# Attention of a two-layer hybrid block: the turned exponentials become the stationary fp32 operand

## The chip, the cores and the metric

The kernel runs on one core of a Trainium2 chip. The metric is device time in microseconds (us), the median of repeated runs. Engines are named as the profile names them: PE (TensorE), PEld (its loads of the stationary operand), DVE (VectorE), ACT (ScalarE), POOL (GpSimd), SP (SyncE).

## The reference

Two layers; each has four mixers of 256 columns side by side, an output projection and an MLP. The change concerns two of the mixers, both attention over 1024 tokens with four heads and values 64 wide. `mla` is causal attention; `nsa` adds three attentions over the same queries (compressed keys, selected blocks, a sliding window), each with its own softmax and a gate. With 16 blocks and `NSA_TOPN = 16`, every block is selected.

```python
def causal_block_attention(q, k, v):
    ...
        s = jnp.einsum('bqhd,bkhd->bhqk', qi, k).astype(jnp.float32)
        s = jnp.where(kpos[None, :] <= qpos[:, None], s, NEG_INF)
        p = jax.nn.softmax(s, axis=-1).astype(v.dtype)
        return jnp.einsum('bhqk,bkhd->bqhd', p, v)
...
        # nsa, per block of 128 queries
        o_c = jnp.einsum('bhqn,bnd->bqhd', p_c.astype(v_cmp.dtype), v_cmp)
        o_s = jnp.einsum('bhqk,bqkd->bqhd', p_s, v_sel)
        o_w = jnp.einsum('bhqk,bkd->bqhd', p_w, v_w)
        return gi[..., 0:1] * o_c + gi[..., 1:2] * o_s + gi[..., 2:3] * o_w
```

## The kernel before

The program is `embed`, then per layer `mixers` (projections, state space, retention), `attention` and `dense` (output projection, MLP). `attention` has two blocks, each closed by a barrier over all engines. The first makes queries, keys and values. The second, the attention stage, is what the change rewrites; the value rows that the first block leaves for it change too.

Work of the stage is cut three ways. A *group* is one sum that is normalised together: eight groups of MLA (two query tiles of 128 by two heads), then for each of eight query tiles the three groups of NSA (selected, window, compressed; four heads each), 32 groups in all. A *unit* is what fits half of the score bank `S` (1024 columns); there are 74. A *piece* is 128 queries of one head by one key tile (64 keys for the compressed branch); four pieces are a *chunk*; a layer has 440 pieces in 114 chunks.

Each unit passes through four steps: `scores` on PE into `S`; `maximum` on DVE; `exponent` on ACT into `E`, queries on the partitions, with the denominator from the activation's accumulator; then, chunk by chunk, `turn` on PE (L2738) transposes E into one of two banks of `ET`, keys on the partitions. Matrix products run on fp32r operands, so every fp32 operand is split into a high and a low part: ACT copies the turned chunk to `eh` (`highs`, L2832), DVE subtracts it from the bank to get `el` (`lows`, L2892). `values` on PE then multiplies: the value tile is the stationary operand, 128 columns of high and low parts against `eh` (L2766), its 64 high columns against `el` (L2767), the exponentials streaming by 128 columns a piece. The sums so come out with queries along the columns, high and low halves of the values on different partitions.

They have to be turned back. ACT copies a group's bank to `sumT` (`copy_out`, L2838), PE turns it in four transposes (L2730), DVE inverts the denominator, adds the two halves (`total`, L2903) and multiplies factor and gate (`write`, L2900 to L2907), and POOL applies the factor and adds the three branches (`finish`, L2620 to L2625).

All orders are written out by hand: `items` is the list of turns and back-turns, `at_step` says which of them stand in the step of which unit. In step n, PE issues the scores of unit n ahead of the step's second item (or its only one), and after item x the values of item x - 2 (`LAG`). DVE takes the maximum of unit n, and ACT the exponential of unit n - 1, ahead of the step's third item or its last one. PE turns a unit's chunks two steps after its scores. Within the MLA groups of the last tiles the compression of the NSA keys runs as well (L2783, plain fp32), from weights that SP brings in eight pieces into three slots.

Of the kernel before, what the change touches and what calls it, by code (L numbers as in the profile page):

```python
# [26 lines left out]
P = 128  # L27
# [6 lines left out]
H = 4  # L34
# [2170 lines left out]
UNIT_LAG, LAG, RING, KEPT = 2, 2, 3, 4  # L2205


def attention(nc, l, proj, proj_T, tok, tab, w, ahead, late, ident, y, rr):
# [11 lines left out]
    with ExitStack() as c:  # L2220
# [15 lines left out]
        vm, v = sbr("vm", [P, NT, H, 2 * HD]), [sbr("v0", [NK, 2 * HD]), sbr("v1", [P, NT, 2 * HD]), sbr("v2", [P, NT, 2 * HD])]  # L2236
        gates, peT = sb("gates", [P, NT, H, NB]), sb("peT", [P, 2, CMP_LEN // 2])
        with ExitStack() as c1:
# [16 lines left out]
            s = c1.enter_context(phase(nc, "c_loaded0", "c_loaded1", "rope_loaded", "loaded", "pe_loaded", "pe_turned", "pe_copied", "up_ready", "q_out", "k_out", "v_high", "v_out", "k_products", "k_rotated",  # L2255
# [5 lines left out]
            with nc.Block() as block:  # L2261
# [11 lines left out]
                def _(pool):  # L2273
# [19 lines left out]

                    key_products()
# [48 lines left out]
                def _(act):  # L2343
                    def take(t):
# [3 lines left out]
                        act.activation(vm[:, t, :, 0:HD], pkv(t)[:, :, NOPE:NOPE + HD], ACT.Copy, scale=rr[:, t, 1:2]).then_inc(s.v_high, 1)  # L2348
# [14 lines left out]
                def _(dve):  # L2363
                    def values(t):
                        dve.wait_ge(s.v_high, t + 1)
                        dve.scalar_tensor_tensor(vm[:, t, :, HD:2 * HD], pkv(t)[:, :, NOPE:NOPE + HD], rr[:, t, 1:2], vm[:, t, :, 0:HD].bitcast(F32),
                                                 ALU.mult, ALU.subtract).then_inc(s.v_out, 1)

# [101 lines left out]
        items, due = [], []  # L2470
        for k in range(C):
            while due and due[0][0] <= len(items):
                items.append(("back", due.pop(0)[1]))
            items.append(("turn", k))
            if k == C - 1 or at_of[k + 1][0] != at_of[k][0]:
                due.append((len(items) - 1 + LAG + 3, at_of[k][0]))
        while due:
            items.append(("back", due.pop(0)[1]) if due[0][0] <= len(items) else ("rest", None))
        X = len(items)
        nth = np.cumsum([0] + [kind != "rest" for kind, _ in items]).tolist()  # L2480
        at_item = {item: x for x, item in enumerate(items)}
        first_chunk = [min(k for k in range(C) if at_of[k][0] == g) for g in range(len(groups))]
        last_chunk = [max(k for k in range(C) if at_of[k][0] == g) for g in range(len(groups))]
        first_item = [at_item["turn", k] for k in first_chunk]
# [32 lines left out]
        with ExitStack() as c1:  # L2517
# [30 lines left out]
            with nc.Block() as block:  # L2548
# [47 lines left out]
                def _(pool):  # L2596
# [47 lines left out]
                    for g in range(3):  # L2644
                        finish(g)
# [355 lines left out]
```

## Time and profile before

| | us |
|---|---|
| median of 3 runs | 2820.01 |
| lowest and highest | 2817.73, 2821.63 |
| span of the profiled execution, first to last instruction | 2814.0 |
| PE, DVE, ACT, POOL busy in it | 2649.3, 1898.8, 1266.8, 309.6 |
| attention stage, layer 0 and layer 1 | 415 to 668, 1802 to 2068 |

The profile has one execution and gives its span; the time around the span, 6 us to the median, is outside any engine's instructions. Times in rows are microseconds from the span's start. Matmuls overlap in the array, so a matmul's duration holds its depth, and the distance between two starts tells what it costs in a stream.

### The profile page before, as it was taken

To read this page: it belongs to the slowest core of one execution; us is meant where nothing else is said; L and a number is where in the kernel's file an instruction comes from. 1 tells how busy PE (TensorE), PEld (TensorE's weight loads), DVE (VectorE), ACT (ScalarE), POOL (GpSimd) and SP (SyncE) were. 2 spreads that over 40 slices of the span, in tenths; PEclk is the share of its full clock that TensorE was granted. 3 is DMA by queue.
4 is the path that set the end of the run, shared out by engine and by line. 5 is a ranking of instruction groups with operands and counts; after the bars stand their busy time and mean duration, and the time that the engine had idled before them with its cause. 6 is when DMAs were issued, how large, how long until landed. Compare 5 with 4: busy or idle time off the path is not lost. (4 is left out here: it accounts for less than half of the span.)

```text
span 2814.0 us, 39302 instructions
## 1 busy us (share of the span) xinstructions
PE 2649.3 (94%) x14644; PEld 2266.6 (81%) x14644; DVE 1898.8 (67%) x2978; ACT 1266.8 (45%) x2311; POOL 309.6 (11%) x304
## 2 busy tenths in 40 slices
PE   5999989888989999999999999897989899999998
PEld 5899868777867887888888998686878688878886
DVE  5654546676787776686956454566767877768778
ACT  3332236665355555433423222556643555543332
POOL 3121223111000000000012122221110000000001
PEclk9999999999999999999999999999999999999999
DMA  4223323102325455997721232430032354479865
GB/s 166 71 68 87 99 78 92 45 1 83 99 69 172 141 158 174 379 322 253 247 79 46 78 101 89 102 90 1 1 120 88 100 164 142 147 251 370 291 227 210
DMA packets 256707, 387.11 MB, mean 138 GB/s; under 512 B 40776, under 2 KB 129288, under 8 KB 256520
## 3 DMA queue, kind: packets, MB, share of 16 engines
q1 hardware_dynamic: 256520, 384.61, 42.3%
q8 instruction: 119, 1.95, 0.3%
q14 instruction: 68, 0.56, 0.1%
HBM read 287.73 MB, written 96.83 MB: 137 GB/s over the span
## 5 line engine op out<-in xcount | busy, mean ns | idle before, releaser
L2892 DVE TENSOR_TENSOR att_el<-att_ET,att_eh 128x512 fp32r<-128x512 f32 (+1 forms) x228 | 152.5, 671 | 117.8 <-ACT att_eh L2832 116.7
L657 POOL TENSOR_TENSOR norm_rstd<-norm_var,norm_power 128x1 f32<-128x1 f32 x32 | 29.3, 914 | 1461.4 <-DVE norm_var L616 1461.4
L2832 ACT ACTIVATE att_eh<-att_ET 128x512 fp32r<-128x512 f32 (+1 forms) x228 | 132.9, 584 | 122.4 <-PE att_ET L2738 61.3
L1642 PE MATMUL mix_acc<-mix_whi,x_hi 128*128 128x256 f32 (+1 forms) x640 | 185.4, 290 | 0.0
L1017 PE MATMUL dense_tr<-mlp_w,mlp_a 128*128 128x512 f32 x448 | 175.1, 391 | 6.1 <-DVE mlp_w L1317 6.1
L1644 PE MATMUL mix_acc<-mix_whi,x_lo 128*128 128x256 f32 (+1 forms) x640 | 180.0, 281 | 0.0
L1643 PE MATMUL mix_acc<-mix_wlo,x_hi 128*128 128x256 f32 (+1 forms) x640 | 179.9, 281 | 0.0
L2738 PE MATMUL att_ET<-ident,att_E 128*128 128x128 f32 (+1 forms) x880 | 140.0, 283 | 37.0 <-ACT att_E L2823 22.4
L1019 PE MATMUL dense_tr<-mlp_w,mlp_a 128*128 128x512 f32 x448 | 174.3, 389 | 0.0
L1018 PE MATMUL dense_tr<-mlp_w,mlp_a 128*128 128x512 f32 x448 | 174.3, 389 | 0.0
L1017 PE MATMUL dense_acc<-mlp_w,mlp_a 128*128 128x512 f32 x448 | 174.3, 389 | 0.0
L1018 PE MATMUL dense_acc<-mlp_w,mlp_a 128*128 128x512 f32 x448 | 174.3, 389 | 0.0
L1019 PE MATMUL dense_acc<-mlp_w,mlp_a 128*128 128x512 f32 x448 | 174.3, 389 | 0.0
L2823 ACT ACTIVATE att_E<-att_S,att_negm 128x64 f32<-128x64 f32 (+8 forms) x256 | 154.9, 614 | 36.6 <-DVE att_negm L2885 30.8
L1125 ACT ACTIVATE mlp_a<-mlp_a_raw 128x1024 fp32r<-128x1024 f32 x72 | 76.3, 1060 | 185.8 <-PE dense_tr L1019 165.6
L2885 DVE TENSOR_REDUCE att_negm<-att_S 128x1 f32<-128x640 f32 (+12 forms) x160 | 136.3, 858 | 30.6 <-PE att_S L2717 29.3
L2738 PEld LDWEIGHTS att_ET<-ident,att_E 128*128 128x128 f32 (+1 forms) x880 | 97.0, 142 | 52.1 <-DVE att_el L2892 35.5
L1315 DVE TENSOR_TENSOR mlp_a<-mlp_a_raw,mlp_a 128x1024 fp32r<-128x1024 f32 x72 | 88.1, 1223 | 68.2 <-ACT mlp_a L1125 68.1
L1607 POOL TENSOR_TENSOR mix_wlo<-ahead,mix_whi 128x2048 fp32r<-128x2048 f32 (+2 forms) x22 | 94.5, 4296 | 258.1 <-ACT mix_whi L1824 258.1
L1643 PEld LDWEIGHTS mix_acc<-mix_wlo,x_hi 128*128 128x128 f32 x640 | 122.8, 192 | 0.1
L1642 PEld LDWEIGHTS mix_acc<-mix_whi,x_hi 128*128 128x128 f32 x640 | 122.7, 192 | 0.1
L1644 PEld LDWEIGHTS mix_acc<-mix_whi,x_lo 128*128 128x128 f32 x640 | 122.6, 192 | 0.0
(434 smaller groups left out, 7786.0 us busy)
## 6 DMA issues: line engine op xcount, KB each, us to landing
mlp_w_raw<-w_mlp SPq DMA_DIRECT2D x124, 512.0 KB, 6.5
blocks<-h SPq DMA_DIRECT2D x32, 1792.0 KB, 8.8
mlp_a_raw<-blocks SPq DMA_DIRECT2D x72, 512.0 KB, 5.0
mlp_raw<-w_mlp SPq DMA_DIRECT2D x66, 512.0 KB, 6.2
ahead<-w_in SPq DMA_DIRECT2D x20, 1024.0 KB, 6.7
mlp_temp<-blocks SPq DMA_DIRECT2D x38, 512.0 KB, 5.0
residual<-h SPq DMA_DIRECT2D x32, 512.0 KB, 4.8
h<-residual SPq DMA_DIRECT2D x32, 512.0 KB, 7.1
```

The costliest lines, as they stand in the source:

```text
L1017: pe.matmul(out, ah, wh, start=(ch == 0 and k == 0), stop=False, skip_group_check=True)
L1018: pe.matmul(out, ah, wl, start=False, stop=False, skip_group_check=True)
L1019: mm = pe.matmul(out, al, wh, start=False, stop=(ch == CH - 1 and k == 1), skip_group_check=True)
L1607: pool.tensor_tensor(wlo[g][:, :, 0:n], raw[:, :, 0:n], whi[g][:, :, 0:n].bitcast(F32), ALU.subtract).then_inc(s.wlo_ready, 1)
L1642: pe.matmul(out, xh, whi[b][:, k, 0:n], start=(k == 0), stop=False)
L1643: pe.matmul(out, xh, wlo[b][:, k, 0:n], start=False, stop=False)
L1644: mm = pe.matmul(out, xl, whi[b][:, k, 0:n], start=False, stop=(k == KT - 1))
L2738: mm = pe.transpose(ET[0:kw, o % 2, j * P:(j + 1) * P], E[:, p.unit % KEPT, at:at + kw], ident[:])
L2823: e = act.activation(E[:, n % KEPT, here], S[:, n % 2, here], ACT.Exp, bias=negm[:, n, r:r + 1], accum_out=den[:, d, h:h + 1])
L2832: act.activation(eh[0:kw, k % RING, cols], ET[0:kw, nth[x] % 2, cols], ACT.Copy).then_inc(s.high_ready, 1)
L2885: dve.tensor_reduce(negm[:, n, first:len(q.rows):step], view[:, first:len(q.rows):step, 0:width], AX.X, ALU.max, negate=True).then_inc(s.m ...
L2892: dve.tensor_tensor(el[0:kw, k % RING, cols], ET[0:kw, nth[x] % 2, cols], eh[0:kw, k % RING, cols].bitcast(F32), ALU.subtract).then_inc(s. ...
```

## The change

- The turned chunk is copied whole, in fp32, to `et` (a ring of four), even chunks by ACT (`copy_even`), odd ones by DVE (`copy_odd`). `highs` and `lows` are gone.
- `values` takes a piece of `et` as the stationary operand and streams 65 columns past it: 64 values in plain fp32 and a column of ones. One matmul per piece. Sums come out with queries on the partitions, the denominator in column 64.
- The back-turns, `sumT`, `den` and the accumulator reads are gone; items are the turns alone. `write` on DVE inverts the denominator in the sums' bank, multiplies the gate, and multiplies the sums into the result or into `total`; POOL only adds (`add`).
- Values `vm`, `vt`, `v0` are held unsplit, with two columns of ones that POOL sets at the head of the first block; the DVE step that made the low part of `vm` is gone, so is POOL's split of `vt`, which is now loaded in place by two DMAs.
- `own_turn` places ACT's exponential behind the first even copy from the step's second item on, and DVE's maximum behind the first odd copy from the third, or else at the step's last item.

```diff
-UNIT_LAG, LAG, RING, KEPT = 2, 2, 3, 4
+UNIT_LAG, LAG, RING, KEPT = 2, 2, 4, 4
+HV = HD + 2
...
-        vm, v = sbr("vm", [P, NT, H, 2 * HD]), [sbr("v0", [NK, 2 * HD]), sbr("v1", [P, NT, 2 * HD]), sbr("v2", [P, NT, 2 * HD])]
+        vm, v0, vt = sb("vm", [P, NT, H, HV]), sb("v0", [NK, HV]), sb("vt", [P, 2, NT, HV])
...
+                    pool.memset(vm[:, :, :, HD:HV].rearrange("p t h n -> p (t h) n"), 1.0).then_inc(s.ones_set, 1)
...
-                            values(t)
...
+        X = C + LAG
...
+        own_turn = lambda n, m, parity: next((x for x in at_step[n][min(m, len(at_step[n]) - 1):] if x % 2 == parity), at_step[n][-1])
+        written_at = [[g for g in range(len(groups)) if last_chunk[g] + LAG + 1 == x] for x in range(X + 1)]
...
-                        if piece == 2:
-                            sp.wait_ge(s.v_low, 2)
...
-                    sp.dma_start(raw_t[:], tokens(tok, 0, 2 * HD)).then_inc(s.t_loaded, 16)
+                    for b in range(2):
+                        sp.dma_start(vt[:, b, :, 0:HD], tokens(tok, b * HD, (b + 1) * HD)).then_inc(s.t_loaded, 16)
...
+                    def turn(k):
+                        if k >= 2:
+                            pe.wait_ge((s.even_copied, s.odd_copied)[k % 2], k // 2)
...
+                        pe.wait_ge((s.even_copied, s.odd_copied)[k % 2], k // 2 + 1)
                         if k == first_chunk[g]:
                             if g >= 2:
-                                pe.wait_ge(s.copied, g - 1)
+                                pe.wait_ge(s.written, g - 1)
...
-                            pe.matmul(out[:, g % 2, cols], value, eh[0:kw, r, j * P:z * P], start=first, stop=False, skip_group_check=True)
-                            mm = pe.matmul(out[0:HD, g % 2, cols], value[:, 0:HD], el[0:kw, r, j * P:z * P], start=False, stop=last, skip_group_check=True)
+                            mm = pe.matmul(sums(g)[:, column, 0:HD + 1], et[0:kw, k % RING, j * P:(j + 1) * P], value, start=first, stop=last,
+                                           skip_group_check=True)
...
-                            e = act.activation(E[:, n % KEPT, here], S[:, n % 2, here], ACT.Exp, bias=negm[:, n, r:r + 1], accum_out=den[:, d, h:h + 1])
+                            e = act.activation(E[:, n % KEPT, here], S[:, n % 2, here], ACT.Exp, bias=negm[:, n, r:r + 1])
...
+                        act.activation(et[0:kw, k % RING, cols], ET[0:kw, 0, cols], ACT.Copy).then_inc(s.even_copied, 1)
...
+                        dve.tensor_copy(et[0:kw, k % RING, cols], ET[0:kw, 1, cols]).then_inc(s.odd_copied, 1)
...
+                        dve.wait_ge(s.valued, last_chunk[g] + 1)
+                        dve.reciprocal(factor[:, g, :], sums(g)[:, :, HD]).then_inc(s.inverted, 1)
+                        dve.wait_ge(s.inverted, g + 1)
...
+                        dve.tensor_tensor(dest, sums(g)[:, :, 0:HD], factor[:, g, :].unsqueeze(2).to_broadcast([P, 4, HD]), ALU.mult).then_inc(s.written, 1)
```

PE at the end of the stage, before: the last turns, the value matmuls in pairs, and the back-turns of the last groups (the last row is eight transposes of two groups).

```order
L2730 MATMUL att_ET<-ident,att_sumT 128x128 x4
L2766 MATMUL att_out<-att_eh,att_v 128x256
L2767 MATMUL att_out<-att_el,att_v 64x256
...
L2738 MATMUL att_ET<-ident,att_E 64x128 x4
...
L2766 MATMUL att_out<-att_eh,att_v 128x512
L2767 MATMUL att_out<-att_el,att_v 64x512
L2730 MATMUL att_ET<-ident,att_sumT 128x128 x8
```

The same place on PE after.

```order
L2687 MATMUL att_ET<-ident,att_E 128x128 x4
L2710 MATMUL att_out<-att_vt,att_et 128x65 x4
L2687 MATMUL att_ET<-ident,att_E 64x128 x4
L2710 MATMUL att_out<-att_vt,att_et 128x65 x12
L2710 MATMUL att_out<-att_v,att_et 128x65 x4
```

The back-turns have left the queue, and the value matmuls of the last chunks stand behind one another with nothing after them.

ACT at the same end, before: high parts, the last exponentials (four rows of 64), and the copies of sums.

```order
L2832 ACTIVATE att_eh<-att_ET 128x512
L2823 ACTIVATE att_E,att_den<-att_S,att_negm 128x64 x4
L2832 ACTIVATE att_eh<-att_ET 128x512
L2838 ACTIVATE att_sumT<-att_out 128x512
L2832 ACTIVATE att_eh<-att_ET 128x512 x2
L2832 ACTIVATE att_eh<-att_ET 64x512
L2838 ACTIVATE att_sumT<-att_out 128x512 x2
```

ACT there after.

```order
L2775 ACTIVATE att_et<-att_ET 128x512
L2767 ACTIVATE att_E<-att_S,att_negm 128x640 x2
L2775 ACTIVATE att_et<-att_ET 128x512
L2767 ACTIVATE att_E<-att_S,att_negm 128x64 x4
L2775 ACTIVATE att_et<-att_ET 128x512
```

Half of the copies have gone to DVE, so two exponentials can stand in a row, and no copy of sums is left.

DVE at the same end, before: low parts, one maximum, one `write`.

```order
L2885 TENSOR_REDUCE att_negm<-att_S 128x4
L2892 TENSOR_TENSOR att_el<-att_ET,att_eh 128x512 x4
L2900 RECIPROCAL att_factor<-att_den 128x4
L2903 TENSOR_REDUCE att_total<-att_ET 128x256
L2907 TENSOR_TENSOR att_factor<-att_factor,att_gates 128x4
L2892 TENSOR_TENSOR att_el<-att_ET,att_eh 64x512
```

DVE there after.

```order
L2820 TENSOR_REDUCE att_negm<-att_S 128x4
L2835 RECIPROCAL att_factor<-att_out 128x4
L2844 TENSOR_TENSOR att_factor<-att_factor,att_gates 128x4
L2852 TENSOR_TENSOR h<-att_out,att_factor 128x256
L2828 COPY att_et<-att_ET 128x512
L2828 COPY att_et<-att_ET 64x512
```

`write` now reads the sums' bank itself and stands ahead of the odd copies.

## Rows read from the trace of the kernel before

**Rows 1.** The page: the span, and TensorE's busy time, share and count.

```profile
span 2814.0 us, 39302 instructions
PE 2649.3 (94%) x14644; PEld 2266.6 (81%) x14644; DVE 1898.8 (67%) x2978; ACT 1266.8 (45%) x2311; POOL 309.6 (11%) x304
```

**Rows 2.** Windows: length, busy us (and count) per engine, granted clock, DMA share, GB/s.

```profile
415.00:668.00 253.00, 224.61 (x1600) 200.55 (x1601) 168.10 (x281) 164.33 (x410) 54.45 (x77) 0.96 0.17 43
1802.00:2068.00 266.00, 231.78 (x1644) 205.78 (x1644) 174.01 (x295) 170.25 (x427) 57.44 (x80) 0.95 0.17 41
415.00:480.00 65.00, 58.55 (x385) 53.54 (x386) 43.76 (x67) 42.42 (x101) 24.65 (x30) 0.89 0.40 93
480.00:505.00 25.00, 25.00 (x205) 24.36 (x204) 10.49 (x15) 9.25 (x17) 5.11 (x9) 1.00 0.35 106
```

**Rows 3.** Lines, whole run, TensorE: count, busy, mean ns, idle before, who ended it.

```profile
L2738 PE MATMUL att_ET<-ident,att_E 128*128 128x128 f32 (+1 forms) x880 | 140.0, 283 | 37.0 <-ACT att_E L2823 22.4 <-DVE att_el L2892 14.2
...
L2712 PE MATMUL att_S<-att_k,att_q 128*128 128x512 f32 (+3 forms) x384 | 94.5, 359 | 8.3 <-ACT att_E L2823 7.8
L2766 PE MATMUL att_out<-att_eh,att_v 128*128 128x256 f32 (+2 forms) x268 | 87.5, 346 | 4.3 <-ACT att_sumT L2838 3.4 <-DVE att_el L2892 0.9
...
L2730 PE MATMUL att_ET<-ident,att_sumT 128*128 128x128 f32 x256 | 43.2, 294 | 11.4 <-DVE att_el L2892 8.0 <-DVE att_total L2903 3.2
```

**Rows 4.** Timeline of TensorE, sparse part: start, us, line, operands, count.

```profile
570.52 0.62 PE L2738 MATMUL att_ET<-ident,att_E 128*128 128x128 f32 x4
...
571.22 0.28 PE L2766 MATMUL att_out<-att_eh,att_v 128*128 128x256 f32 x1
571.34 0.28 PE L2767 MATMUL att_out<-att_el,att_v 128*64 128x256 f32 x1
571.46 0.60 PE L2730 MATMUL att_ET<-ident,att_sumT 128*128 128x128 f32 x4
```

**Rows 5.** Timeline of TensorE in the compression (plain fp32).

```profile
499.23 2.03 PE L2783 MATMUL att_out<-att_u,ahead 128*128 128x63 f32 x16
501.08 0.62 PE L2738 MATMUL att_ET<-ident,att_E 128*128 128x128 f32 x4
```

**Rows 6.** Lines, whole run, ScalarE and VectorE.

```profile
L2892 DVE TENSOR_TENSOR att_el<-att_ET,att_eh 128x512 fp32r<-128x512 f32 (+1 forms) x228 | 152.5, 671 | 117.8 <-ACT att_eh L2832 116.7
L2832 ACT ACTIVATE att_eh<-att_ET 128x512 fp32r<-128x512 f32 (+1 forms) x228 | 132.9, 584 | 122.4 <-PE att_ET L2738 61.3 <-PE att_out L2767 60.4
...
L2823 ACT ACTIVATION_READ_ACCUMULATOR att_E<-att_S,att_negm 128x1 f32 x256 | 52.3, 204 | 0.0
L2903 DVE TENSOR_REDUCE att_total<-att_ET 128x256 f32<-128x512 f32 x64 | 42.2, 660 | 0.0
L2838 ACT ACTIVATE att_sumT<-att_out 128x512 f32<-128x512 f32 x64 | 38.4, 600 | 26.9 <-PE att_ET L2730 24.5 <-PE att_out L2767 2.3
...
L2366 DVE SCALAR_TENSOR_TENSOR att_vm<-att_up,rr_lat,att_vm 128x256 fp32r<-128x256 f32 x16 | 7.7, 482 | 27.5 <-ACT att_vm L2348 27.5
```

**Rows 7.** Lines of GpSimd in the block ahead of the stage, layer 0.

```profile
L2282 POOL TENSOR_TENSOR att_kp<-att_kr,att_rope 128x128 f32<-128x128 f32 x1 | 0.5, 458 | 11.3 <-DMA att_kr<-projections_tok 11.3
```

**Rows 8.** Timeline: two waits of TensorE; idle time before and releaser in brackets.

```profile
579.57 0.63 ACT L2850 ACTIVATE att_q<-att_raw 64x512 fp32r<-64x512 f32 x1
580.22 0.79 ACT L2823 ACTIVATE att_E<-att_S,att_negm 128x640 f32<-128x640 f32 x1
...
581.25 0.63 PE L2738 MATMUL att_ET<-ident,att_E 128*128 128x128 f32 x4 [1.53 <-ACT att_E L2823]
...
2057.01 0.66 PE L2738 MATMUL att_ET<-ident,att_E 128*128 128x128 f32 x4 [0.54 <-DVE att_el L2892]
```

**Rows 9.** Timeline: the end of the stage, layer 1.

```profile
2061.97 0.39 PE L2767 MATMUL att_out<-att_el,att_v 64*64 64x512 f32 x1
...
2066.23 0.72 POOL L2625 TENSOR_TENSOR h<-h,att_total 128x256 f32<-128x256 f32 x1
2067.95 2.37 PE L723 MATMUL dense_tr<-ident,h 128*128 128x128 f32 x10 [3.53 <-PEq L123]
```

More of the change, by code:

```diff
@@ L2465, in attention @@
         C = len(chunks)
[L2470 to L2481, printed above, removed]
+        X = C + LAG
         first_chunk = [min(k for k in range(C) if at_of[k][0] == g) for g in range(len(groups))]
         last_chunk = [max(k for k in range(C) if at_of[k][0] == g) for g in range(len(groups))]
-        first_item = [at_item["turn", k] for k in first_chunk]
-        last_item = [at_item["turn", k] for k in last_chunk]
         item_step, step = [], 0
-        for kind, k in items:
-            step = max(step, at_of[k][1]) if kind == "turn" else step
+        for x in range(X):
+            step = max(step, at_of[x][1]) if x < C else step
             item_step.append(step)
@@ L2668, in _ @@
                     pool.tensor_copy(k1[0][HD:P, 0:NCMP], k1[0][0:HD, 0:NCMP]).then_inc(s.cmp_copied, 1)
-                    pool.wait_ge(s.cmp_copied, 1)
-                    for g in range(6, len(groups)):
-                        finish(g)
+                    for m in range(len(added)):
+                        add(m)
                 @block.tensor
@@ L2776, in compress @@
                             pe.wait_ge(s.u_ready, 4)
[L2777 removed]
+                            pe.wait_ge(s.written, 6)
                         for at in range(2):
@@ L2790, in compressed_out @@
                         pe.wait_ge(s.small_loaded, 64)
-                        pe.wait_ge(s.copied, 7)
+                        pe.wait_ge(s.written, 7)
                         for a in range(2):
@@ L2803, in _ @@
                                 scores(n)
-                            turn(x)
-                            if valued_after(x) is not None:
-                                values(valued_after(x))
+                            if x < C:
+                                turn(x)
+                            if x >= LAG:
+                                values(x - LAG)
                             for piece in range(PARTS):
@@ L2855, in _ @@
                         for k in at_step[n]:
-                            if 1 <= n <= U and k == behind(n, 2):
+                            if k < C and k % 2 == 0:
+                                copy_even(k)
+                            if 1 <= n <= U and k == own_turn(n, 1, 0):
                                 exponent(n - 1)
-                            if items[k][0] == "turn":
-                                highs(k)
-                            for g in copied_after[k]:
-                                copy_out(g)
                             if KEYS0 <= k < KEYS0 + 4:
@@ L2895, in write @@
[L2895 to L2907 removed]
+                        dve.wait_ge(s.turned, k + 1)
@@ L2917, in _ @@
                         for k in at_step[n]:
-                            if n < U and k == behind(n, 2):
+                            for g in written_at[k]:
+                                write(g)
+                            if k < C and k % 2:
+                                copy_odd(k)
+                            if n < U and k == own_turn(n, 2, 1):
                                 maximum(n)
-                            if items[k][0] == "turn":
-                                lows(k)
-                            if items[k][0] == "back":
-                                write(k)
                             if k == TOK0 + 1:
```

197 lines of the change are left out of this document (68 added, 129 removed).

## Prediction, made before the changed kernel was run

> **What bounds the kernel now.** I read the page's busy part first: TensorE is busy for 2649.3 of 2814.0 us [rows 1], so the program is TensorE's queue with short holes in it. What the attention stage is worth has to be read there, in the two stretches that run the changed code, one per layer: 253 us and 266 us long, TensorE busy for 224.6 and 231.8 of them, VectorE for about 168 and 174, ScalarE for about 164 and 170, and a mean granted clock of 0.96 and 0.95 [rows 2]. So inside the stage too TensorE is the fullest engine, with two kinds of loss: holes (about 60 us over both layers) and time at the lower clock.
>
> The lines view says what ended the holes [rows 3]. Turns of E (L2738) waited 22.4 us for ScalarE's exponentials and 14.2 us for VectorE's low parts; turns of the sums back (L2730) 8.0 us for low parts and 3.2 us for the reduction `total`; the value matmuls (L2766) 3.4 us for ScalarE's copy `sumT` and 0.9 us for low parts; scores (L2712) 7.8 us for exponentials. Two families then: about 30 us behind exponentials, and 14.2 + 8.0 + 0.9 + 3.4 + 3.2 = 29.7 us behind the splitting of the turned tile and the way back of the sums. The change touches the second family, and TensorE's work.
>
> **TensorE's own work, part by part.** The busy figures contain pipeline depth, so I price by spacing of starts.
>
> *Turning the sums back goes.* All 256 matmuls of L2730 [rows 3] vanish, since with the exponentials stationary the sums come out with queries on the partitions. Four of them span 0.60 us and one lasts about 0.273, so they start (0.60 - 0.273) / 3 = 0.109 us apart [rows 4]: 256 x 0.109 = 28 us of pure issue. Nothing hides it: it stands in the busiest engine's queue.
>
> *Value matmuls change form.* Today a piece of 128 queries is streamed twice, high and low part, mostly two pieces to a pair of matmuls. The second pair in [rows 4] starts at 571.22 and the next work at 571.46: 0.24 us for two pieces, 0.12 a piece. The new one has 128 stationary columns of plain fp32 and streams 65. The trace has nearly this shape: the compression (L2783), plain fp32, 128 by 128 stationary, 63 columns streamed. Sixteen of them start from 499.23 on and the next work at 501.08, so 0.116 us each [rows 5]. There are 880 pieces, as many as turns of E [rows 3]: 880 x 0.116 = 102 us after, against 880 x 0.12 = 106 before. I take 0, since two more columns stream; the bounds are -10 (the spacing of a turn, 0.109) and +5 (0.126, a hundredth of a us over the row for the two further columns).
>
> One rule of the skill speaks against exactly this edit. The Trainium skill, "FP8 and Floating Point Precision", section "TensorE Precision Notes", has true fp32 as four passes through the array. Streaming alone would then be, as an estimate from that page, 4 x 65 columns at 2.4 GHz = 0.108 us, under the 0.116 of the row, and the sum would stand; only if every pass had its own load of the stationary tile would it change, and that is a rival below. The measured 63-column row, which holds everything that such a matmul costs, is what I go by.
>
> **The chain around it.** Now a turned tile goes to ScalarE (`highs`, 584 ns mean), then to VectorE (`lows`, 671 ns), and only then may its bank be turned into again [rows 6]. After, it is copied once, even chunks by ScalarE, odd ones by VectorE; a bank is free after one of the two. A VectorE copy of this size is not in the trace; its nearest rows are the subtraction at 671 and the reduction at 660 ns [rows 6], and I take 0.67 us, with half of that as the lower bound. So the release of a bank comes about 0.6 us earlier. A hole at such a wait is like the 0.54 us ahead of the turn at 2057.01 [rows 8]: most close. ScalarE sheds 114 of 228 copies (67 us), 256 reads of the accumulator (52.3 us), which go because the column of ones makes the denominator, and 64 copies of sums (38.4 us) [rows 6]. VectorE sheds 152.5 us of `lows`, takes on 114 x 0.67 = 76, and swaps 64 reductions of 660 ns for 64 products of half as many elements (0.33 to 0.66 us). GpSimd loses one product per group. All of these are off the path while TensorE is full; what they buy is shorter queues ahead of the copies.
>
> New waits: VectorE's `write` now waits for the last value matmul of a group and stands ahead of the next odd copy and of the next maximum. It runs about a us (reciprocal, gate, product) while TensorE turns the next chunk and streams another, 0.9 us by [rows 4], so the copy behind it is late by little. TensorE's first value matmul of a group waits for `write` two groups back in place of `copy_out`; where groups have one chunk (the first two tiles) that can bite. Of the 29.7 us I therefore let 22 go and 8 stay under new names. Bounds: 0 stay, 20 stay.
>
> **The exponentials' waits stay.** They come from the order of work, not from the split: at 579.57 ScalarE is still copying queries, the exponential comes at 580.22, and TensorE's turn at 581.25 had stood still for 1.53 us [rows 8]. ScalarE gets lighter, and at half the steps no copy stands ahead of the exponential; on the other hand TensorE reaches the wait sooner, for it lost 28 us of filler. I set these against each other and take 0, bounds -15 and +25.
>
> **End of the stage.** The last value matmul starts at 2061.97 and lasts 0.39, the next stage's first turn starts at 2067.95 [rows 9]: 5.6 us for copy, turn back, reduce, gate, product, add and barrier. After, reduce and turn are gone: reciprocal, gate, product (together about 1 us), the add of 0.72 and the 1.0 us that the barrier takes after the add's end at 2066.95, so 2.8 us. That is 2.8 us less per layer, 5.6 in all.
>
> **Clock.** A mean of 0.96 and 0.95 between levels of 1.2 and 2.4 GHz is 20 and 27 us at the lower one, worth up to 23 us. The stretches with holes have it (0.89 between 415 and 480), the dense compression does not (1.00 from 480 to 505) [rows 2]. Fewer holes should bring some back: I take -3, bounds -12 and 0.
>
> By the Trainium skill, "TensorE: Matmul & The Clock Gate", section "Part 4: PE-mode transpose", transposes do not count as TensorE activity in the way other matmuls do. What the change removes are transposes, so by that rule dips would rather become fewer, and the term would lie towards -12; the dips that the rows show could as well come from the holes.
>
> **Ahead of the stage,** VectorE loses 16 instructions of 482 ns that made the values' low part (L2366) [rows 6] while the up-projections run: 0 to -7.7 us, and I take -1, a choice that no row settles. GpSimd's four new memsets stand there ahead of its first product, which waited 11.3 us for its data in any case [rows 7]; that wait hides them, and without it they would cost GpSimd about a us. SP issues the values' load as two DMAs in place of one, for groups that come after all eight dense ones, and the third weight piece no longer waits for GpSimd's split of the values: 0 for both.
>
> **Sum.** -28 + 0 - 22 + 0 - 5.6 - 3 - 1 = -59.6 us. The profiled span goes from 2814 to about 2754; 6 us lie between that span and the median of 2820.0, and they are not touched. The forecast is 2760 us.
>
> **Rivals.**
>
> *The exponential chain takes over.* TensorE's freed time becomes waiting for exponentials. For: 30 us of such waits exist already, and steps with a single chunk have little between one unit's turns and the next unit's scores. Against: ScalarE is 157 us lighter and VectorE some 76. It costs the upper bound of that term, +25, and some of the 8: 2785 to 2805, 2792 in the middle.
>
> *Nearly all holes close.* The other 8 us go, exponentials come 15 us sooner, the clock gives back 9 more: 2728.
>
> *Slower: the clock falls.* The value matmuls stream a quarter of the columns they did in the same time. If TensorE were granted the lower clock for much of the stage, all its work there would stretch. Today's work is 519 x 0.955 = 496 us at full clock, 436 after the 60 us; at a mean of 0.75 that is 581, which is 62 longer than today: 2882. It decides below a mean of 436 / 519 = 0.84. Against: 1.00 over the compression, which is of this shape.
>
> *Slower still: each of four passes loads its own stationary tile*, so that a value matmul costs 4 x 0.116. That adds 880 x 0.348 = 306 us: about 3066. The compression's row excludes it unless it holds for another reason there; it is the case in which the change does not do what it says.
>
> **How the numbers follow.** Chances: forecast (2742 to 2779) 0.60, nearly all holes 0.13, exponential chain 0.16, clock 0.06, four loads 0.02, nothing left of the gain 0.03. The range takes in both neighbours: down to 2725, which is the forecast less the 8 and the 15 us of holes and 12 of value matmuls and clock together, and up to 2793, the forecast with the exponentials' bound of 25 and 8 more. About 0.2% (6 us) is what a measurement of this kernel can tell from no change. Faster by more than that 0.89, within 0.03, slower 0.08.
>
> **What would show it.** In the profile after: value matmuls 880 strong, starting 0.116 us apart; no turn of sums; TensorE's holes behind copies of the turned tile together under 10 us, those behind exponentials near 30; the tail from last value matmul to next stage under 3.5 us; a granted clock of 0.95 or better in both stretches. Wrong it would be if the value matmuls start over 0.13 us apart, if holes behind exponentials pass 50 us, or if the clock in these stretches falls.

## The result, and the profile after

The changed kernel is slower: 2860.32 us (median, 2848.95 to 2872.97), against 2820.82 us for the kernel before. The ratio is 1.0142, with a 95% interval of 1.0112 to 1.0172. The forecast was 2760 us with a range that ended at 2793, so it missed by 100 us and on the wrong side. One of the four executions of the run with half of the streamed columns, 3070.42 us, was in a slower state and is left out of its time and ratio below.

The four runs do not scatter at random: the granted clock of TensorE was 0.982 in the shortest, 0.977 and 0.976 in the two next and 0.973 in the longest. The profiled one is the shortest, 2848.95 us. Its span is 2847.0 us, so about 2 us lie outside the span, and most of the 6 us that were put there for the kernel before are the distance of its profiled execution from the median.

The page after, for [rows 1]:

```profile
span 2847.0 us, 39798 instructions
PE 2704.6 (95%) x15292; PEld 2346.1 (82%) x15292; DVE 1801.0 (63%) x2846; ACT 1151.9 (40%) x1877; POOL 261.7 (9%) x238
```

ScalarE lost 115 us and VectorE 98, where the prediction had 157 and some 76, and GpSimd lost 48. TensorE, the engine that bounds the kernel, did not lose 28 us: it gained 55 us and 648 instructions. The lines of TensorE, whole run, for [rows 3]:

```profile
L2687 PE MATMUL att_ET<-ident,att_E 128*128 128x128 f32 (+1 forms) x880 | 141.4, 284 | 28.2 <-ACT att_E L2767 28.2
L2710 PE MATMUL att_out<-att_vt,att_et 128*128 128x65 f32 x1056 | 137.5, 276 | 0.0
L2671 PE MATMUL att_S<-att_k,att_q 128*128 128x512 f32 (+3 forms) x384 | 97.9, 369 | 10.9 <-ACT att_E L2767 10.7
L2710 PE MATMUL att_out<-att_vm,att_et 128*128 128x65 f32 x576 | 73.2, 268 | 0.0
```

The reader is to see two things. First the counts: with the compressed branch's 128, line L2710 is there 1056 + 576 + 128 = 1760 times. The code has 880 such matmuls, one to a turn of E. Second the releasers: no hole is left behind the splitting of the turned tile or the way back, and the holes behind the exponentials have grown. The windows of both stages, the beginning and the part with the compression, for [rows 2]:

```profile
411.40:696.40 285.00, 259.13 (x1976) 245.94 (x1977) 130.66 (x237) 112.40 (x210) 33.69 (x46) 0.95 0.15 39
1816.00:2099.80 283.80, 257.54 (x1976) 244.34 (x1977) 130.67 (x237) 112.42 (x209) 33.67 (x46) 0.95 0.16 39
411.40:476.00 64.60, 60.19 (x419) 56.59 (x419) 29.66 (x52) 28.60 (x50) 19.57 (x24) 0.92 0.41 93
476.00:504.00 28.00, 26.62 (x219) 26.02 (x219) 8.51 (x12) 8.31 (x12) 2.24 (x4) 1.00 0.30 95
```

From the first score to the next block's first turn, the stages now take 285.1 and 283.9 us, against 266.5 and 267.2 before: 35 us more in sum. The rest of the program is 2 us shorter: the first stage begins at 411.4 instead of 415.7, and half of those 4.3 us are lost again behind it. Of the 4.3 us, 3.3 are there before the up-projections start (381.0 in place of 384.3), ahead of all that the change touches.

**Where the 35 us come from.** Every stretch of both stages goes here to the matmul that starts it, up to the start of the next one; where TensorE stood idle in between, it goes to what ended the hole. Worked out from the starts in the traces, in us (the last two columns are the experiments e11 and e12, below):

```
                                     before   after     e11     e12
turns of E and value matmuls          210.9   291.5   285.8   191.5
turns of the sums back                 27.1     0       0       0
scores, masks                         171.8   177.9   173.9   170.9
compression                            30.5    31.0    31.0    31.0
holes behind exponentials              42.9    62.2     8.4    33.4
holes behind splitting, way back       42.8     0       0       2.2
stage's end and start                   7.6     6.3     6.9     7.9
sum                                   533.6   568.9   505.9   436.8
```

The planned savings are there in full: 27 and 43 us. Turns and value matmuls took 81 back (turns 16, from 89 to 105, and value matmuls 64, from 122 to 186), exponentials 19 and scores 6. (A hole counts from the last start here, so it is larger than the idle time in the lines view: behind exponentials the idle time alone is 31.3 us before and 46.4 after.)

**Two matmuls in place of one.** One chunk of four tiles in the timeline of the changed kernel, which answers [rows 4] and [rows 8]:

```profile
599.62 0.81 DVE L2820 TENSOR_REDUCE att_negm<-att_S 128x1 f32<-128x640 f32 x1
...
600.64 0.66 PE L2687 MATMUL att_ET<-ident,att_E 128*128 128x128 f32 x4
...
601.02 0.97 PEld L2710 LDWEIGHTS att_out<-att_vt,att_et 128*128 128x128 f32 x8
601.13 1.00 PE L2710 MATMUL att_out<-att_vt,att_et 128*128 128x65 f32 x8
601.33 0.60 ACT L2775 ACTIVATE att_et<-att_ET 128x512 f32<-128x512 f32 x1 [3.30 <-PE att_ET L2687]
601.82 0.79 ACT L2767 ACTIVATE att_E<-att_S,att_negm 128x640 f32<-128x640 f32 x1
...
602.66 0.97 PE L2671 MATMUL att_S<-att_k,att_q 128*128 128x512 f32 x4 [0.53 <-ACT att_E L2767]
```

Four tiles are turned by four matmuls, but their values take eight, each with a load of 128 columns of its own. Their median spacing at full clock is 0.112 us. So a plain fp32 matmul costs 0.22 us here, and 1760 x 0.112 = 197 us in all.

[Rows 5] showed the same thing and I did not see it: the compression has 64 matmuls per layer in the code, 128 in both, and the trace has 256. The "x16" of that row were eight matmuls. The changed kernel's rows agree:

```profile
L2726 PE MATMUL att_out<-att_u,ahead 128*128 128x63 f32 x192 | 24.4, 298 | 0.0
...
L2726 PE MATMUL att_out<-att_u,att_w 128*128 128x63 f32 x64 | 8.3, 298 | 0.0
```

The rule that the prediction cited from the Trainium skill, "FP8 and Floating Point Precision", section "TensorE Precision Notes", of four passes for true fp32, is borne out by another plain fp32 line, the up-projection with 384 streamed columns:

```profile
384.74 0.81 PE L2318 MATMUL att_up<-ahead 128*128 128x384 f32 x2
385.38 0.81 PE L2319 MATMUL att_up<-ahead 128*128 128x384 f32 x2
```

Two records start 0.64 us ahead of the next line, 0.32 each, which is 2 cycles a column at 2.4 GHz. L2318 is issued 16 times in the code, once for each tile of each layer, and is there 32 times. Two records to a matmul make four cycles a column, as four passes would.

**The exponentials.** In the chunk above the maximum ends at 600.43, so the exponential could start. ScalarE stands idle until 601.33, waiting for the turn of the chunk, copies it, and only then starts the exponential at 601.82; the scores behind it wait 0.53 us. The lines of ScalarE and VectorE, for [rows 6], tell it for the whole run:

```profile
L2767 ACT ACTIVATE att_E<-att_S,att_negm 128x64 f32<-128x64 f32 (+8 forms) x256 | 142.5, 614 | 35.3 <-DVE att_negm L2820 28.2 <-PE att_ET L2687 6.7
L2775 ACT ACTIVATE att_et<-att_ET 128x512 f32<-128x512 f32 (+1 forms) x114 | 68.0, 597 | 289.3 <-PE att_ET L2687 289.3
```

```profile
L2828 DVE COPY att_et<-att_ET 128x512 f32<-128x512 f32 (+2 forms) x114 | 74.4, 653 | 178.9 <-PE att_ET L2687 178.6
L2852 DVE TENSOR_TENSOR att_total<-att_out,att_factor 128x256 f32<-128x256 f32 x32 | 13.6, 425 | 1.1
```

ScalarE stood idle for 289.3 us ahead of its copies, waiting for turns, and only 28.2 us ahead of exponentials, waiting for maxima: the copy takes its place in the queue first and waits there.

**The end of the stage**, for [rows 9], in the first layer:

```profile
692.42 1.10 PE L2710 MATMUL att_out<-att_v,att_et 64*128 64x65 f32 x8
...
694.72 0.72 POOL L2603 TENSOR_TENSOR h<-h,att_total 128x256 f32<-128x256 f32 x1 [0.56 <-DVE att_total L2852]
...
696.42 1.30 PE L723 MATMUL dense_tr<-ident,h 128*128 128x128 f32 x5 [2.90 <-PEq L123]
```

From 693.52 to 696.42 are 2.9 us, where it was 5.6.

### The profile page after: what moved, and what is told of

It is laid out like the page before. It is cut to its first block and busy times, and to the rows that moved or that the text cites. A ratio compares the mean times of both kernels' runs of the same rounds, so it can differ in the third digit from the quotient of the medians.

```text
span 2847.0 us, 39798 instructions
## 1 busy us (share of the span) xinstructions
PE 2704.6 (95%) x15292; PEld 2346.1 (82%) x15292; DVE 1801.0 (63%) x2846; ACT 1151.9 (40%) x1877; POOL 261.7 (9%) x238
## 5 line engine op out<-in xcount | busy, mean ns | idle before, releaser
L2828 DVE COPY att_et<-att_ET 128x512 f32<-128x512 f32 (+2 forms) x114 | 74.4, 653 | 178.9 <-PE att_ET L2687 178.6
L2775 ACT ACTIVATE att_et<-att_ET 128x512 f32<-128x512 f32 (+1 forms) x114 | 68.0, 597 | 289.3 <-PE att_ET L2687 289.3
L2687 PE MATMUL att_ET<-ident,att_E 128*128 128x128 f32 (+1 forms) x880 | 141.4, 284 | 28.2 <-ACT att_E L2767 28.2
L2767 ACT ACTIVATE att_E<-att_S,att_negm 128x64 f32<-128x64 f32 (+8 forms) x256 | 142.5, 614 | 35.3 <-DVE att_negm L2820 28.2
L2710 PE MATMUL att_out<-att_vt,att_et 128*128 128x65 f32 x1056 | 137.5, 276 | 0.0
L2710 PEld LDWEIGHTS att_out<-att_vt,att_et 128*128 128x128 f32 x1056 | 133.8, 199 | 0.0
```

Source lines behind the costliest of these rows:

```text
L2687: mm = pe.transpose(ET[0:kw, k % 2, j * P:(j + 1) * P], E[:, p.unit % KEPT, at:at + kw], ident[:])
L2710: mm = pe.matmul(sums(g)[:, column, 0:HD + 1], et[0:kw, k % RING, j * P:(j + 1) * P], value, start=first, stop=last, skip_group_check=True)
L2767: e = act.activation(E[:, n % KEPT, here], S[:, n % 2, here], ACT.Exp, bias=negm[:, n, r:r + 1])
```

## The experiments

Two theories stood at the start. The first: a plain fp32 matmul is two matmuls, each bounded by its own load, and that alone cost the gain. The rival: the clock, which fell a little, is the cause, since few columns stream past each load.

### One pass in place of two

```diff
-        vm, v0, vt = sb("vm", [P, NT, H, HV]), sb("v0", [NK, HV]), sb("vt", [P, 2, NT, HV])
+        vm, v0, vt = sbr("vm", [P, NT, H, HV]), sbr("v0", [NK, HV]), sbr("vt", [P, 2, NT, HV])
...
-            E, et = sb1("E", [P, KEPT, 1024]), sb1("et", [P, RING, 4 * P])
+            E, et = sb1("E", [P, KEPT, 1024]), sr1("et", [P, RING, 4 * P])
```

`sbr` and `sr1` declare fp32r, the one-pass type, where `sb` and `sb1` declare fp32. The stream is 66 columns wide, the second column of ones included. Here and in the later one-pass runs the low halves of values and exponentials, which the kernel before carried, are left out.

> The changed kernel with the turned chunk and the values declared fp32r, so that a value matmul is one pass over 66 columns (the low-order product is left out). Theory, two passes with two loads: in the changed kernel a value matmul in plain fp32 runs as two matmuls, each with its own load of 128 stationary columns, 0.112 us apart. Then there are 880 matmuls on that line instead of 1760, 880 x 0.112 = 99 us of issue go, some 15 to 25 of them come back as waits for exponentials: 2775 us (2760 to 2790), below the kernel before. Rival, the loss is waits for exponentials and the lower clock: the time stays within 20 us of the changed kernel, 2835 or more.

Measured: 2862.53 us, ratio 1.0177 (1.0128 to 1.0226). L2710 is there 880 times at 0.112 us, so half of the value work went, as theory said. Yet the time did not fall, and by the time alone the rival had it: the mean clock was 0.947, and in the two attention regions (from 10 us ahead of the first up-projection to 8 us behind the stage, here and below) it stood at 1.2 GHz for 150 and 116 us, against 38 and 38 in the changed kernel. Two stretches of the stages:

```profile
425.00:665.00 240.00, 209.72 (x1230) 196.26 (x1228) 104.50 (x189) 92.59 (x171) 25.14 (x33) 0.75 0.14 34
1830.00:2070.00 240.00, 207.87 (x1250) 194.72 (x1250) 105.76 (x193) 95.64 (x179) 29.77 (x38) 0.78 0.17 43
```

At that level a value matmul starts every 0.214 us and a turn every 0.213. The holes behind the exponentials grew to 69.8 us. What stays open after it is whether the columns or the holes brought the clock down.

### Half of the stationary columns

```diff
-  mm = pe.matmul(sums(g)[:, column, 0:HD + 1], et[0:kw, k % RING, j * P:(j + 1) * P], value, ...
+  mm = pe.matmul(sums(g)[0:HD, column, 0:HD + 1], et[0:kw, k % RING, j * P:j * P + HD], value, ...
```

Half of the queries of each tile are left out.

> The changed kernel with 64 instead of 128 stationary columns in each value matmul (the sums of queries 64 to 127 of each tile are left out), still plain fp32, still 65 columns streamed, still two passes. If the load of the stationary tile sets the spacing, it goes from 0.112 to about 0.06 us and 1760 x 0.052 = 92 us go, less 15 to 25 that come back as waits: 2785 us (2770 to 2805). If the streamed columns set it, the time stays at that of the changed kernel (2845 to 2870).

Measured: 2834.77 us, ratio 1.0056 (1.0041 to 1.0071). The median spacing fell from 0.112 to 0.058 us with the same 1760 matmuls and 65 streamed columns, so the load sets it. The Trainium skill, "TensorE: Matmul & The Clock Gate", section "LDWEIGHTS (loading the stationary operand)", puts a load at its columns over 1.2 in ns, which is 107 ns for 128 and 53 for 64; both spacings lie 5 ns above that, so the traces agree. Of the 95 us of work that this should save (1760 x 0.054), 26 reached the end, far less than expected. Worked out as in the table, value matmuls fell by 58 us, but turns took 21 us more, since the last turn of a chunk now started 0.203 us ahead of its first value matmul in place of 0.109; why it did is open. The holes behind the exponentials took 13 us more (idle time 46.4 to 61.0). So a stage that is relieved of TensorE work comes up, in part, against the exponentials.

### Half of the streamed columns

```diff
-  value = vm[:, p.key, p.head, 0:HD + 1] if b is None else ...
+  value = vm[:, p.key, p.head, HD // 2:HD + 1] if b is None else ...
```

Half of each head's value columns are left out; 33 columns stream.

> The changed kernel with 33 instead of 65 columns streamed in each value matmul (half of the value columns are left out), 128 stationary columns as before, two passes. If the load sets the spacing, nothing changes beyond VectorE's shorter products: 0.112 us and 2845 to 2870 us. If the streamed columns set it, it falls to about 0.06 us and the time to about 2785 us.

Measured: 3024.69 us, ratio 1.0754 (1.07 to 1.0809), which neither expectation had. At full clock the spacing stayed at 0.112, as a load-bound matmul must. But the clock fell to a mean of 0.914, with 263 and 212 us at 1.2 GHz in the two regions, and with holes behind the exponentials of only 31.9 us:

```profile
425.00:665.00 240.00, 226.85 (x1209) 215.34 (x1208) 78.00 (x145) 74.06 (x142) 22.71 (x32) 0.66 0.16 40
```

This is the prediction's clock rival, in another kernel: here fewer streamed columns, with TensorE's instructions else the same, cost 164 us against the changed kernel.

### The kernel before, with a quarter of the turns back

```diff
-                            for j in range(4):
+                            for j in range(1):
                                 mm = pe.transpose(ET[:, o % 2, j * P:(j + 1) * P], sumT...
```

The other three quarters of the sums are left out.

> The kernel before with one of the four transposes of each turn of the sums (the other three quarters of each group's sums are left out; the reduction after it reads the one quarter four times, so VectorE's work is unchanged). 192 matmuls go. If TensorE is the bound, as the prediction priced it, 192 x 0.109 = 21 us go: 2799 us (2792 to 2806). If the turns back hide in TensorE's holes, the time stays above 2812 us.

Measured: 2806.84 us, ratio 0.9964 (0.9952 to 0.9975), so 12 us of the 192 x 0.109 = 21. That is a little short of the expected range. Turns of E now wait 20.0 us for low parts, where it was 14.2 in [rows 3]. Even issue time of the fullest engine is not worth its whole length where a short wait stands behind it.

### 128 streamed columns, in one pass and in two

Values of 64 columns and 64 of ones stream past each load, for nothing while the load sets the spacing.

```diff
-HV = HD + 2
+HV = 2 * HD
```

> The changed kernel with the values and the turned copy in the one-pass fp32 type, as in the run before that streamed 66 columns, but with 128 columns streamed past each load (64 values and 64 ones; nothing is left out of the result). 880 matmuls at 0.112 us, still bounded by the load, so at full clock the work is that of the 66-column run. Theory (the clock falls because few columns stream per load): granted clock 0.975 or more in the mean, time 2765 to 2790 us. Rival (the clock falls for another reason, such as fewer matmuls between the waits): clock stays near 0.947 and time 2850 to 2870 us.

Measured: 2821.27 us, ratio 1.0012 (0.9997 to 1.0027), clock 0.964, low-clock time 150 us in both regions (147 in an expectation below, over a shorter stretch), where the 66 columns had 266. The spacing is 0.113, the holes behind the exponentials 71.7 us. It lies between both expectations: of the 205 us that the 66-column run had at the low clock beyond the kernel before, the wider stream took 116 away.

> The changed kernel, plain fp32 and so two matmuls with a load each, with 128 columns streamed instead of 65 (the added ones are extra denominators, nothing is left out). 128 columns at 2 cycles each are 0.107 us at 2.4 GHz, below the 0.112 us of the load. Theory (a load sets the spacing, and the clock follows the columns per load): spacing 0.111 to 0.113, low-clock time no more than the 31 us per layer of the kernel before, time 2842 to 2852 us with less scatter than the changed kernel's 2849 to 2873. Rival (columns cost time also behind a load): spacing 0.12 to 0.14, time 2875 to 2910. Rival (clock unrelated to columns): as the changed kernel, 2849 to 2873.

Measured: 2848.52 us (2845.92 to 2851.05), ratio 1.0105 (1.0088 to 1.0121). The spacing is 0.112 with twice the columns, the low-clock time 44 us in place of 75, the clock 0.986. Its median lies 12 us below the changed kernel's, but the intervals of the two ratios overlap, so a gain of that size is likely and not shown. It scatters over 5 us instead of 24, at clocks of 0.985 and 0.986 in place of 0.973 to 0.982: what differed from run to run in the changed kernel was the clock.

### The kernel before in one pass

```diff
-  dve.wait_ge(s.high_ready, k + 1)
-  dve.tensor_tensor(el[0:kw, k % RING, cols], ET[...], eh[...].bitcast(F32), ALU.subtract).then_inc(s.low_ready, 1)
+  dve.wait_ge(s.turned, nth[x] + 1)
+  if k >= RING:
+      dve.wait_ge(s.valued, k - RING + 1)
+  dve.tensor_copy(eh[0:kw, k % RING, cols], ET[0:kw, nth[x] % 2, cols]).then_inc(s.low_ready, 1)
...
-  mm = pe.matmul(out[0:HD, g % 2, cols], value[:, 0:HD], el[0:kw, r, j * P:z * P], ...
```

ScalarE's `highs` goes too.

> The kernel before with the exponentials' low half left out: one copy of the turned tile by VectorE in place of ScalarE's copy and VectorE's subtraction, and one matmul of 128 stationary columns (value high and low) over up to 512 streamed columns. Half of the 106 us of value matmuls goes (53), the splitting chain loses one of its two engines (some 20 of the 30 us of waits), ScalarE is relieved of its copies. Long streams keep the clock at 0.98. Time 2735 to 2760 us. Rival (less work only opens the exponential holes, or the clock falls as in the one-pass run of the changed kernel): exponential holes over 60 us or clock under 0.96, time 2780 to 2830.

Measured: 2765.44 us, ratio 0.9811 (0.9797 to 0.9826), at a clock of 0.979; holes behind the exponentials 34.8 us. The old orientation with one pass less beats both kernels, 5 us outside of what was expected.

### Who stands ahead of the exponentials

All copies of the turned tile on VectorE:

```diff
-                            if k < C and k % 2 == 0:
-                                copy_even(k)
...
-                            if k < C and k % 2:
+                            if k < C:
                                 copy_odd(k)
```

> The changed kernel with all copies of the turned tiles on VectorE, none on ScalarE; else unchanged. Theory (ScalarE's copies stand ahead of the exponentials, which is why the holes behind the exponentials rose from 31 to 46 us): holes fall to 20 to 32 us, time 2835 to 2850 us. Rival (the row maxima on VectorE set when the exponentials can start, and now stand behind twice the copies): holes stay at 46 us or grow, and holes behind the copies come in, time 2860 to 2890 us.

Measured: 2790.55 us, ratio 0.9896 (0.9881 to 0.9911). The holes fell further than expected, from 46.4 to 10.8 us, and the low-clock time from 75 to 31; the time lies 44 us below the expected range. It is 70 us below the changed kernel although TensorE's work is the same. The load on ScalarE could still be the cause, so the next run moves nothing but two lines:

```diff
-                            if k < C and k % 2 == 0:
-                                copy_even(k)
                             if 1 <= n <= U and k == own_turn(n, 1, 0):
                                 exponent(n - 1)
+                            if k < C and k % 2 == 0:
+                                copy_even(k)
```

> The changed kernel with one thing in another order on ScalarE: where both stand at one item, the exponentials go ahead of the copy of the turned tile. Theory (the place of the copy, which waits for the turns, delays the exponentials): holes behind the exponentials fall from 46 to 15 to 30 us, of which up to 10 come back as waits for the even copies, time 2815 to 2845 us. Rival (ScalarE's load or VectorE's maxima set them): holes stay at 40 to 50, time as the changed kernel's 2849 to 2873.

Measured: 2786.74 us (2786.47 to 2789.53), ratio 0.9893 (0.9878 to 0.9908), 74 us below the changed kernel with the same instructions, and 28 below the range that the theory had. It is the order. The holes behind the exponentials are 6.3 us, low-clock time is 31 us, the clock 0.987. Its timeline of ScalarE, and its turns of E:

```profile
590.42 0.79 ACT L2767 ACTIVATE att_E<-att_S,att_negm 128x640 f32<-128x640 f32 x1 [2.28 <-DVE att_negm L2820]
591.52 0.60 ACT L2775 ACTIVATE att_et<-att_ET 128x512 f32<-128x512 f32 x1 [0.30 <-PE att_ET L2687]
```

```profile
L2687 PE MATMUL att_ET<-ident,att_E 128*128 128x128 f32 (+1 forms) x880 | 137.7, 278 | 3.7 <-ACT att_E L2767 3.6
```

The exponential now starts when its maximum is there and not when a turn is. No waits for the even copies came back. The column e11 of the table shows what the order is worth in the stages: 54 us of holes, 6 of turns and value matmuls and 4 of scores. (These 63 us are between the profiled executions, and the changed kernel's is 11 us below its median.)

### Columns or holes

The edit is that of the one-pass run, with 128 columns or with 66, and with it the one that moves all copies to VectorE.

> The changed kernel with all copies of the turned tiles on VectorE (2790.55 us as measured) and, on top, values and turned copy in the one-pass fp32 type with 128 columns streamed past each load. 880 instead of 1760 matmuls at 0.112 us: 98 us less work on TensorE. Theory (half of what the one-pass runs lost came from the exponential holes behind ScalarE's copies): holes grow by 25 to 45 us from 11, clock 0.97 to 0.985, time 2730 to 2765 us. Rival (the clock falls by the columns per load alone): low-clock time as in the one-pass run with 128 columns, 147 us in both layers, and time 2765 to 2790.

> As the run beside it, but with 66 columns streamed past each load instead of 128. Spacing stays 0.112, so at full clock the same time. Theory (few columns per load bring the clock down whatever the holes are): clock 0.945 to 0.955, time 50 to 90 us above the 128-column run. Rival (holes brought it down, and with the copies on VectorE they are gone): clock at 0.97 or more and time within 15 us of the 128-column run.

Measured: with 128 columns 2731.89 us, ratio 0.9687 (0.9669 to 0.9705), holes 30.1 us, low-clock time 55 us; with 66 columns 2740.09 us, ratio 0.9742 (0.9699 to 0.9785), holes 29.9, low-clock time 82. The windows of the 66-column run, for those of the first experiment:

```profile
425.00:665.00 240.00, 221.77 (x1552) 206.98 (x1551) 167.62 (x299) 90.84 (x157) 29.46 (x39) 0.91 0.19 54
1830.00:2070.00 240.00, 223.99 (x1524) 203.02 (x1524) 175.22 (x306) 88.16 (x153) 17.93 (x27) 0.98 0.21 68
```

These stretches reach 15 and 79 us past the stages of this run, which end at 650 and 1991. Over the whole stages, with 66 columns in both, the clock was 0.76 and 0.80 with holes of 70 us, and 0.90 and 0.97 with holes of 30. The low-clock time of the four one-pass runs, this pair and the two before it, shows that columns and holes both count, and the columns more where there are holes: 266 us with 66 columns and 70 us of holes, 150 with 128 and 72, 82 with 66 and 30, 55 with 128 and 30. So the rival of this pair holds: with 30 us of holes the narrow stream costs 8 us, and not 50 to 90; with 70 us of holes it cost 41 (2862.53 against 2821.27). Why the chip grants which level is not settled by this; the runs only show which kernels got it.

### Both mended

The edits shown above taken together: the exponentials ahead of the copy, one pass, 128 columns.

> The changed kernel with the exponentials ahead of the even copy (2786.74 us as measured) and values and turned copy in the one-pass fp32 type with 128 columns streamed past each load. 98 us less work on TensorE than 2786.74, of which the run with all copies on VectorE gave back some 40 (holes 11 to 29, clock 0.988 to 0.981). Theory (the same 98 less the same growth of holes and low clock): holes 20 to 30 us, clock 0.975 to 0.985, time 2715 to 2740 us. Rival (with PE faster ScalarE's copies become a link in the chain, as its holes of 72 us in the other order suggest): holes over 50 or waits for the even copies over 15, time 2750 to 2800.

Measured: 2720.65 us (2718.61 to 2726.25), ratio 0.9644 (0.9628 to 0.966), as theory had it: holes 23.8 us, clock 0.982. It beats both kernels, at the price of the low halves. Two chunks of it, with four value matmuls to four turns:

```profile
562.37 0.61 PE L2687 MATMUL att_ET<-ident,att_E 128*128 128x128 f32 x4
562.75 0.64 PE L2710 MATMUL att_out<-att_vt,att_et 128*128 128x128 f32 x4
563.22 0.63 PE L2687 MATMUL att_ET<-ident,att_E 128*128 128x128 f32 x4
563.61 0.64 PE L2710 MATMUL att_out<-att_vt,att_et 128*128 128x128 f32 x4
```

## Why the prediction was wrong

The step that failed is "Value matmuls change form", with its 880 x 0.116 = 102 us and the sentence that the 63-column row "holds everything that such a matmul costs". The 0.116 was right (0.112 measured), the 880 was not. I took the count from the turns of E, which are one record each, and the price from a row whose records I took for matmuls of the code, without setting that row's count against the loop that issues it. Where I predicted 0, and at most 5 us more, turns and values together take 81 us more.

The other side of the term was low as well: the value matmuls of before take 122 us from start to start, without the 59 that end in a hole, and not 106, for within a chunk the first high part has 0.20 us to the low part behind it; I had the price from the cheaper second pair of [rows 4]. And the turns of E, which the sum left as they were, cost 16 us more: the last turn of a chunk took only 0.028 us there ahead of its value matmul, and takes 0.109 after.

Point by point:

- *What bounds the kernel* held: TensorE, and the stage is where the time moved.
- *Turns back*, -28: 27.1 us are gone. Alone, by the quarter experiment, such turns bring a bit over half of their length.
- *Splitting chain*, 22 of 29.7 us to go: all of it went. `write` in front of the odd copies held up nothing.
- *Exponentials*, 0 with a bound of +25: +15 us of idle time. The sentence "at half the steps no copy stands ahead of the exponential" does not hold: by the order lists of the two kernels, no copy of the same step stands ahead of it in 21 of a layer's 74 steps, where it was 35 before. In 38 steps the copy of the exponential's own item had moved from behind it to ahead of it; the diff shows it, and I priced ScalarE's load and not its order. Two lines put back take 40 of the 46 us away. The rival "the exponential chain takes over" named this place and priced it at 25 us.
- *End of the stage*, -2.8 per layer: -2.7 from the last value matmul's end. But the sum had part of it twice, since the last eight turns back and a wait for `total` lie in that stretch and stand in the two terms above as well: in the table, where each stretch counts once, only 1.3 us over both layers are left for it.
- *Clock*, -3: the low-clock time rose from 61 to 75 us, which is +7 by half of its length. By the rule of the Trainium skill, "TensorE: Matmul & The Clock Gate", section "Part 4: PE-mode transpose", fewer transposes should have meant fewer dips; in these traces the dips grew, from 61 to 75 us, while 256 transposes went, and so did the holes behind exponentials.
- *Ahead of the stage*, -1 (0 to -7.7): about 0. From the first up-projection to the first score it was 31.4 and 31.1 us before and is 30.4 and 31.8 after.

Of the rivals, "each of four passes loads its own stationary tile" had the mechanism, with two loads in place of four. I gave it 0.02 because of the row that I had misread. The clock rival was set aside with "1.00 over the compression, which is of this shape". In the changed kernel the clock did stay near that of before: 0.95 in both stages, where it was 0.96 and 0.95. But the compression had no holes in those rows, and kernels with half of the columns, or with one pass and holes, did lose the clock, up to 164 us.

## What to carry to other kernels

Before a row prices a new instruction, set its count in the trace against the count in the code: a factor of two there is a factor in the price. Where an engine's queue is rewritten, ask at each step which of two instructions is released first, and let that one stand first; the same instructions in another order were worth 74 us here. And take work off TensorE only together with the waits around it: the one pass with 66 columns (99 us less work) brought nothing while the holes stayed, and with the order mended and 128 columns streamed it brought 66 us (2786.74 to 2720.65).

## What the runs showed of the hardware

A plain fp32 matmul with 128 stationary columns ran as two records with a load each: 0.112 us apiece with 33, 65 or 128 streamed columns at full clock, 0.058 with 64 stationary columns. A plain fp32 turn of 128 by 128 was one record at 0.109 us. Twice as many streamed columns at the same spacing (65 to 128) took most of the scatter off, at a clock of 0.985 or 0.986 in place of 0.973 to 0.982; the 12 us between the medians are not clear of the intervals. And the granted clock went with the shape of the whole stage: 0.914 with 33 columns in two passes and 32 us of holes; in one pass, 0.947 with 66 and 70 us, 0.964 with 128 and 72 us, 0.976 with 66 and 30 us, 0.981 with 128 and 30 us.
